# A decoder layer on eight cores: squares, input scaling and norm products put elsewhere in VectorE's queue

**Trace summary.** One profiled execution on the slowest core, in us unless ns is written; L12 is line 12 of the kernel. 1 busy time (PEld: TensorE's weight loads), 2 busy tenths in 40 slices (PEclk: granted clock), 3 DMA queues, 4 the chain that ended last, 5 costly groups with the idle time before them and its releaser, 6 DMA issues.

```text
span 1331.9 us, 21798 instructions; the slowest of 8 cores (1325.6 to 1331.9 us)
## 1 busy us (share of the span) xinstructions
PE 1225.8 (92%) x6760; PEld 647.1 (49%) x6760; DVE 853.8 (64%) x1544; ACT 654.0 (49%) x1093; POOL 266.1 (20%) x341
## 2 busy tenths in 40 slices
PE   2889899899999999998889998999999999999993
PEld 1333344344444555555555654555555555555552
DVE  4678888876675434435667776666666666666654
ACT  1789899766557434424455553222222222222554
POOL 3233443222255200010120110010010100100594
PEclk9999999899999999999999999999999999999997
DMA  9768783302100580071000462015060150600138
GB/s 121 100 104 116 93 118 43 47 4 32 18 1 1 93 224 1 1 104 24 0 1 1 57 97 38 1 17 79 1 95 2 13 83 1 87 10 1 42 64 148
DMA packets 56559, 69.46 MB, mean 52 GB/s; under 512 B 1920, under 2 KB 49152, under 8 KB 56448
## 3 DMA queue, kind: packets, MB, share of 16 engines
q0 software_dynamic: 45664, 51.13, 28.1%
q1 hardware_dynamic: 10784, 16.95, 5.6%
HBM read 110.80 MB, written 8.39 MB: 89 GB/s over the span
## 4 chain that ended last, share of the span: by engine, by line
PE 79%; DVE 9%; issue 4%; ACT 4%; DMA 2%; DVEq 0%; POOL 0%; ACTq 0%; POOLq 0%
PE ps L181 77%; DMA WS<-w_in 2%; DVE mx L1121 2%; PE ps L287 1%; DVE RX L496 1%; DVE RX L511 1%; DVE RX L523 1%; DVE XTB L540 1%; PE ps L291 1%; DVE XTB L1215 1%; ACT RX L427 1%; PE ps L996 1%; ACT WS L450 1%; DVE RX L1140 1%; ACT L799 0%
## 5 line engine op out<-in xcount | busy, mean ns | idle before, releaser
L181 PE MATMUL ps<-WS 128*128 128x410 bf16 (+1 forms) x1398 | 256.5, 338 | 6.9 <-DVE XTB L1061 3.4
L181 PE MATMUL ps<-WS,XTB 128*128 128x410 bf16 x1270 | 244.4, 339 | 9.5 <-DVE RX L1375 3.5
L1322 ACT ACTIVATE KVR<-ps,pvs 128x410 f32<-128x410 f32 x120 | 83.0, 692 | 288.4 <-PE ps L181 288.4
L181 PE MATMUL ps<-XTB,WS 128*128 128x416 bf16 (+2 forms) x1024 | 214.3, 361 | 7.4 <-DVE XTB L540 5.9
L181 PEld LDWEIGHTS ps<-WS 128*128 128x128 bf16 x1398 | 135.8, 98 | 116.0 <-issue 10.8
L181 PE MATMUL ps<-MIXR,WS 128*128 128x410 bf16 (+2 forms) x992 | 185.5, 333 | 0.5 <-DVE RX L911 0.5
L181 PEld LDWEIGHTS ps<-WS,XTB 128*128 128x128 bf16 x1270 | 123.8, 98 | 111.9 <-issue 16.7
L181 PE MATMUL ps<-TMP,WS 128*128 128x410 bf16 (+1 forms) x864 | 164.9, 337 | 3.0 <-DVE RX L1140 3.0
L181 PEld LDWEIGHTS ps<-XTB,WS 128*128 128x128 bf16 x1024 | 98.6, 99 | 108.1 <-issue 23.9
L1368 DVE TENSOR_TENSOR WS<-KVR,ps 128x410 bf16<-128x410 f32 x120 | 68.9, 575 | 108.1 <-ACT KVR L1327 108.1
L1375 DVE TENSOR_TENSOR RX<-ps,RX 128x410 f32<-128x410 f32 x240 | 131.2, 577 | 8.9 <-PE ps L181 6.7
(11 more groups left out here) (159 smaller groups left out, 1426.0 us busy)
## 6 DMA issues: line engine op xcount, KB each, us to landing
WS<-w_up POOLq DMA_DIRECT2D x24, 512.0 KB, 11.9
XTB<-xT POOLq DMA_DIRECT2D x22, 512.0 KB, 9.9
RX<-xT SPq DMA_DIRECT2D x5, 1640.0 KB, 22.7
y<-RX SPq DMA_DIRECT2D x16, 410.0 KB, 6.5
XTB<-w_down POOLq DMA_DIRECT2D x6, 1024.0 KB, 20.7
XTB<-xT POOLq DMA_DIRECT2D x10, 416.0 KB, 8.9
WS<-w_in POOLq DMA_DIRECT2D x8, 512.0 KB, 9.4
WS<-w_kv POOLq DMA_DIRECT2D x4, 1024.0 KB, 12.0
```

The lines of the kernel that those rows point to most:

```text
L181: ins = h.matmul(out, l, r, start=(i == 0), stop=(i == len(pairs) - 1))
L1322: h.activation(out=acc[k % 4], in_=PS[k % 3][:, 2:2 + TU], func=AF.Identity, scale=P("fcw", 48 + hc), bias=P("fcb", hc)).then_inc(s_aff, 1)
```

**Timings so far.**

| what | before |
|---|---|
| measured, median of 3 runs | 1332.23 us (1331.99 to 1333.09) |
| the profiled execution's own time | 1333.42 us |
| its span, slowest core | 1331.9 us |
| TensorE (PE) busy | 1225.8 us, 92% |
| VectorE (DVE) busy | 853.8 us, 64% |
| ScalarE (ACT) busy | 654.0 us, 49% |
| mean granted TensorE clock, by core | 0.98 to 0.983 |
| 250 to 412 us (own tiles): PE, DVE busy | 145.51, 112.78 us of 162 |
| 820 to 1310 us (FFN): PE, DVE busy | 486.46, 317.62 us of 490 |

**Task.**

```python
h = rms_norm(x, mix_norm_g)
lru_x, lru_gate, conf_a, conf_b = split(h @ w_in)
lru_x = causal_dwconv(lru_x, lru_conv_w, lru_conv_b)             # 4 taps
y_lru = rg_lru(lru_x, ...) * gelu(lru_gate)                      # gates r, i; scan over positions
c = causal_dwconv(conf_a * sigmoid(conf_b), conf_conv_w, ...)    # 31 taps
c = silu(layer_norm(c, ...))
x = x + concat([y_lru, c]) @ w_out

q = rms_norm(x, xa_norm_g) @ w_q
k, v = split(rms_norm(mem, mem_norm_g) @ w_kv)                   # 256 memory tokens
x = x + softmax(q @ k.T / 16) @ v @ w_o                          # 4 heads

g, u = split(rms_norm(x, ffn_norm_g) @ w_up)
x = x + (gelu(causal_dwconv(g, ...)) * u) @ w_down
return rms_norm(x, final_norm_g)
```

**Change tried.** No instruction is added or left out. The order of calls changes:

- TensorE, tile 11: the first `z` block of tile 12 comes behind the last gates `G` and the sum of squares `ss`, where it stood ahead of those gates.
- VectorE, own tiles: the squares of the tile after the next and the scaling of the next tile's input stand in four pieces between the gate products and scans; before, they stood in one piece around the last gate copy `gc`.
- VectorE, around tile 12: the scaled input of tile 12 comes ahead of the squares of tile 13, and `z` copies come later. The products of the memory's norm at tile 4 are split in three.
- Attention: the norm sum of position tile 2 stands inside the query projection of tile 1. Its norm products are taken between the copies of the transposed probabilities of tile 0; half of tile 3's go to the same place in tile 1. Before tile 4, the reciprocals and scalings of the probabilities come sooner.
- FFN: the eight norm products of tile 4 (norm 9) are divided 3, 3, 2 over the first three steps.

```diff
@@ pe_lru, tiles 0 to 11
                 pe_G(h, t, 2)
-                pe_Z(h, n, 0)
+                if n < OWN0:
+                    pe_Z(h, n, 0)
                 pe_G(h, t, 3)
...
                 pe_ss(h, RS_AT(t)[0])
+                if n == OWN0:
+                    pe_Z(h, n, 0)
                 pe_Z(h, n, 1)
@@ dve_lru, own tiles
                     dve_lx(h, t, 3)
+                    dve_xsq(h, t + 2, 0)
+                    dve_xsq(h, t + 2, 1)
                     dve_scan(h, t - 1, 1)
                     dve_cin(h, t, 1)
                     dve_st(h, t, 2)
+                    dve_xsq(h, t + 2, 2)
+                    dve_xsq(h, t + 2, 3)
                     dve_scan(h, t - 1, 2)
+                    dve_hT(h, t + 1, (0, 1))
                     dve_st(h, t, 3)
                     dve_cin(h, t, 2)
+                    dve_hT(h, t + 1, (2, 3))
                     dve_cin(h, t, 3)
...
                     dve_gc(h, n, 2)
-                    if n + 1 < NT:
-                        dve_hT(h, n + 1)
                     dve_gc(h, n, 3)
-                    if t + 3 < NT:
-                        for i in range(4):
-                            dve_xsq(h, t + 3, i)
@@ dve_lru, tiles 0 to 11
+                elif n < OWN0:
+                    dve_xsq(h, NX(t - 1), 2)
+                    dve_xsq(h, NX(t - 1), 3)
                 else:
-                    for i in (range(4) if t - 1 == 2 else (2, 3)):
-                        dve_xsq(h, NX(t - 1), i)
-                if n == OWN0:
                     dve_hT(h, OWN0)
-                if 7 <= t - 1 <= 10:
+                if t == 4:
+                    dve_mT(h, range(3))
+                if 7 <= t - 1 < 10:
                     dve_wg(h, 2 * t - 15)
                 dve_scan(h, t - 1, 0)
-                if t > 2:
+                if 2 < t and n < OWN0:
                     dve_zx(h, n, 0)
...
                     dve_xsq(h, nx, 0)
                     dve_xsq(h, nx, 1)
-                if t <= 2:
+                else:
+                    dve_xsq(h, NX(t - 1), 2)
+                    dve_xsq(h, NX(t - 1), 3)
+                    dve_wg(h, 7)
+                if t == 4:
+                    dve_mT(h, range(3, 6))
+                if t <= 2 or n == OWN0:
                     dve_zx(h, n, 0)
...
                 if n == OWN0:
-                    for j in range(3):
+                    for j in range(4):
                         dve_gc(h, n, j)
-                    dve_hT(h, n + 1)
-                    dve_gc(h, n, 3)
-                    for i in range(4):
-                        dve_xsq(h, nx, i)
@@ pe_att (act_att has the inverse norm at the same places)
-            pe_q(h, 1, range(8))
+            pe_q(h, 1, range(4))
+            h.wait_ge(s_xadd, 40)
+            pe_ssn(h, 2, 7)
+            pe_q(h, 1, range(4, 8))
...
-                pe_ssn(h, (2, 4, 6, 7, 8)[u], 7)
+                if u > 0:
+                    pe_ssn(h, (4, 6, 7, 8)[u - 1], 7)
@@ dve_att
-                late = u in (2, 3)
+                late = u in (0, 2, 3)
...
                         if u == 4:
                             dve_hn(h, n - 1, (2 * hh, 2 * hh + 1))
+                        elif u == 0:
+                            dve_hn(h, 2, (2 * hh, 2 * hh + 1))
+                        elif hh in (1, 2):
+                            dve_hn(h, 3, (2 * hh + 2, 2 * hh + 3))
...
-                    if u < 4 and m in (5, 6):
+                    if u < 3 and m in (5, 6):
                         dve_pn(h, u + 1, m - 5)
+                    if u == 3 and m in (5, 6):
+                        dve_pn(h, 4, m - 5)
+                        dve_rd(h, 4, m - 3)
+                    if u == 3 and m == 6:
+                        dve_pn(h, 4, 2)
...
                     dve_hn(h, 3, (2, 3))
                     evac_q(h, 2, (6,))
-                    dve_hn(h, 3, (4, 5))
-                    dve_hn(h, 3, (6, 7))
@@ dve_ffn
-                if s == 0:
-                    dve_hn(h, 9)
+                if s < 3:
+                    dve_hn(h, 9, range(3 * s, min(3 * s + 3, 8)))
```

More of the change, by code:

```diff
@@ L488, in dve_xsq @@
         def dve_xsq(h, n, i):
+            if n >= NT:
+                return
             W = TW[n]
@@ L531, in dve_lx, with dve_hT @@
             h.tensor_copy(out=lxb[g % 2][:, 0:W], in_=PS[3 + g % 3][:, 0:W]).then_inc(s_lxb, 1)
-        def dve_hT(h, t):
+        def dve_hT(h, t, part=range(4)):
+            if t >= NT:
+                return
             W = TW[t]
@@ L536, in dve_hT @@
             h.wait_ge(s_xsq, 4 * t + 4)
-            for i in range(4):
+            for i in part:
                 x_ = xT[t % 3][:, 2 * i:2 * i + 2, 0:W]
@@ L590, in dve_wg, with dve_mT @@
                             op0=ALU.mult).then_inc(s_wgD, 1)
+        def dve_mT(h, ks):
+            h.wait_ge(s_rsm, 1)
+            for k in ks:
+                h.scalar_tensor_tensor(out=mT[:, k, :], in0=mT0[:, k, :], scalar=P("gm", k), in1=rsm[:, :],
+                                       op0=ALU.mult, op1=ALU.mult).then_inc(s_mT, 1)
         def dve_lru(h):
@@ L675, in dve_lru @@
                 if t == 4:
[L676 to L679, removed]
+                    dve_mT(h, range(6, 8))
                 dve_lx(h, n, 0)
+                if t == 2:
+                    dve_xsq(h, nx, 0)
+                    dve_xsq(h, nx, 1)
                 dve_zx(h, n, 2)
@@ L990, in pe_T @@
                 h.wait_ge(s_xadd, 40)
-            if hh < 2 and u > 0:
-                h.wait_ge(s_lnn, ((0, 0), (4, 3), (6, 5), (6, 7), (6, 8))[u][hh])
+            if hh < 2:
+                h.wait_ge(s_lnn, ((2, 3), (4, 3), (6, 5), (6, 7), (6, 8))[u][hh])
             for mc in range(2):
@@ L1100, in act_att @@
             act_sq(h, 2, range(4, 8))
-            evac_q(h, 1, (1, 3, 5, 7))
+            evac_q(h, 1, (1, 3))
+            act_rsn(h, 2, 7)
+            evac_q(h, 1, (5, 7))
             for u in range(5):
@@ L1106, in act_att @@
                         evac_q(h, u + 1, (5 + hh,))
-                act_rsn(h, (2, 4, 6, 7, 8)[u], 7)
+                if u > 0:
+                    act_rsn(h, (4, 6, 7, 8)[u - 1], 7)
                 if u < 4:
@@ L1190, in dve_att @@
                         dve_max(h, u + 1, 3)
-                    if u < 4 and m in (5, 6):
+                    if u < 3 and m in (5, 6):
                         dve_pn(h, u + 1, m - 5)
+                    if u == 3 and m in (5, 6):
[3 more added lines that the diff above has]
+                        dve_pn(h, 4, 2)
                 if u < 3:
                     evac_q(h, u + 2, (0,))
-                if u < 4:
+                if u < 3:
                     dve_rd(h, u + 1, 2)
```

**Effect.** The kernel needs nearly the same time, 0.33% more.

| what | before | after |
|---|---|---|
| measured, median of the runs | 1332.23 us | 1338.55 us |
| ratio to before, 95% interval | | 1.0033 (1.0016 to 1.0049) |
| profiled execution's own time | 1333.42 us | 1339.47 us |
| its span, slowest core | 1331.9 us | 1337.9 us |
| TensorE busy | 1225.8 us | 1226.4 us |

Some executions are longer, with one die at a lower clock (one of after, 1404.96 us); the ratios leave them out, and so do all medians from here on, by which before has 1332.23 us and after 1337.88 us. The forecast was 1320.5 us. VectorE has the same 1544 instructions and is busy 6.3 us longer: some of them take longer than before.

The account below looks back on a forecast made before the run. TensorE, busy 92% of the span, was taken to bound the kernel. The terms: 1332.2 - 5 (own tiles) + 1 (first own tile) - 5 (attention) - 2.8 (FFN) = 1320.4 us; predicted 1320.5, range 1314 to 1328.

Parts of the forecast that it names:

- Splitting the memory's norm products in three: Memory products at tile 4: VectorE is full before and after, so the split changes nothing.
- Attention: Query projection and transposes: waits of 2.4, about 2.8 and about 1.2 us go, 1.5 come back; net 5 us won.
- The first own tile: Tile 12's z block: the 5.9 us wait becomes some 9 us idle, with gate products behind it; +1 us.
- The own tiles: Four gate-product waits, 8.1 us in all, go; later z copies cost 3; net about 5 us won.
- The FFN: First down projection: eight norm products cost 2.8 us, three in their place next to nothing; 2.8 us won.
- The way to slower that the forecast named: Own tiles: z copies 3 us late each, 12 us against 8.1 won; kernel 1336 us; slower had chance 0.06.

**Why the prediction was wrong.**

The forecast was 1320.5 us, 12 us faster; the kernel took 1338.55, 6.3 us slower (0.3% by the ratio, interval 0.16 to 0.49%). The main cause: VectorE's norm products, which read two inputs from SBUF, run in two places beside GpSimd work that reads SBUF, and in their new order they are held up there: one memory product took 5.8 us in place of 0.48, and pairs in attention up to 2.41 us in place of 1.19. With GpSimd held back in those two places, by one wait each, and nothing else changed, the kernel took 1326.43 us, where the kernel before took 1332.71 on the same chip. The forecast priced each moved instruction by its duration in the old place. Two of its gains were wrong besides: attention's without the overlap, and the FFN's.

The Trainium skill, page SBUF — State Buffer, section "Who interferes with whom", says that a VectorE instruction with two SBUF inputs contends with a GpSimd instruction that reads SBUF, as the second input comes through an interface that both share. The traces agree: a product took 5.8 us in place of 0.48, and a pair of others 2.41 in place of 1.19. The Trainium skill says on the same page, section "SBUF: two separate sides", that of such a pair the one that starts first has the interface for its whole instruction and the other waits. In the kernel before this fits: VectorE's last memory product was under way and GpSimd's first took 0.14 us longer. On the struck cores it doesn't: by the records VectorE's product had started first, and it waited for four instructions in a row.

Point by point:

- Splitting the memory's norm products in three was forecast to change nothing, since VectorE is full there before and after. This step failed: from tile 4's first gate to tile 5's it was 5.8 us more, 27.3 us in place of 21.5, on the struck cores (five of eight in the profile), and about 1 us more on two spared ones. In one piece the last product was still running when GpSimd began, and GpSimd's first product took 1.40 us in place of 1.26, no more. Of the two products left for the end the first started 0.57 us ahead of GpSimd's four and waited for them all. The slowest core sets the time, so it doesn't help that three cores escaped. With GpSimd waiting for the last product (0.56 us of its time) that stage fell from 27.3 to 22.0 us and the kernel took 1333.0 us.
- Attention was forecast to win 5 us and lost 5.4, the largest miss of all steps. The wait of 2.4 us ahead of the query projection did go. But the products between the copies of the transposed probabilities ran beside GpSimd's squares of tile 3, at 1.92 to 2.41 us a pair, TensorE idled through tile 0, and its clock fell from 1.00 to 0.74 of full speed in the 20 us there. With the squares held back the kernel took 1330.68 us. Even with both overlaps removed attention wins only 0.7 us of the 5 (182.8 us from the first scores to the FFN, against 183.5; 1.5 us by the median of all eight cores): that step was also counted too high by itself. The four pairs between the copies of tile 0 put back 2.5 us and not 1.5: the scores of tile 1 come 8.0 us after the first transpose, where it was 6.9 with a norm sum of 1.4 us in between. In tile 1 the wait of 2.76 us for transposed probabilities went as forecast, but half of tile 3's norm products now stand between the copies there, for which the forecast counted nothing; in the changed kernel waits of 0.64, 0.94, 1.01 and 0.92 us took its place. And ahead of tile 4's transposes the wait fell from 2.31 to 1.96 us, where 1.2 us were to go.
- The first own tile was forecast at +1 us with some 9 us of idle time, and cost 2.9. The direction and mechanism were right: the z block waits behind the sum of squares, whose squares come after the scaling, two scans and two gate products. TensorE idled 7.6 us and VectorE then 5.35 us for the z block behind it, at a granted clock of 0.81 over that stage, where it was 0.86. With z block and squares in the old order, on top of the two waits, the kernel took 2.1 us less. The size was off by 1.9 us.
- The own tiles were forecast to win 5 us and won 6.4. The waits for the gate product (8.1 us) went, but what came instead was other than the forecast said: 6.6 us of waits of the z block for the scaled input of its tile, not a late z copy. The idle time fell by only 3 us (130.1 - 120.25 against 123.6 - 116.77). The other 3.5 are TensorE busy less with the same work, at a granted clock of 1.00 and not 0.97, which the forecast didn't count. So its 5 us came close by luck.
- The FFN was forecast to win 2.8 and won 0.7, and not in the way forecast. Three norm products in place of eight were to cost next to nothing; instead the wait of 2.75 us for the additions became one of 1.28, one of 1.13 and one of 1.01 us, in the first three steps. All waits for additions in the FFN grew from 3.5 to 4.1 us. The stage is shorter since the first eight matmuls of the down projection took 1.56 us at a granted clock of 1.00, where they took 2.77 at 0.53.
- The way to slower that the forecast named (z copies 3 us late in every own tile, 1336 us in all) didn't happen: the own tiles became 6.4 us shorter. That the kernel came out near that time is chance.

A sign of such collisions stood in the trace before. Near the end of the own tiles, at 374.6 us, a scaling product, two inputs in SBUF, took 3.23 us beside GpSimd's products (min, median and max of its line, in ns):

```profile
L540 DVE TENSOR_TENSOR XTB<-XTB,RX x20: 1010/1015/3234, 254.1 to 379.6; 128x832 bf16<-128x832 bf16 x20
```

The forecast took the 3.82 us of an undisturbed block of four and never asked what GpSimd does at the new place. After the change the same line has no such case; its longest is 1.02 us. That is worth little: TensorE's wait there was 2.21 us, against 1.92 to 2.01 at the three other gate products.

**What to carry to other kernels.**

Before a VectorE instruction with two SBUF inputs is moved, look at GpSimd's timeline at the new place: its price there isn't its price at the old one. Where the two must meet, let GpSimd wait if it has slack; here 0.56 us of its time was worth about 5 us. An overlap that did no harm in the old order, as that of the memory products, may do harm in the new one. On several cores compare the same instruction on all of them: a largest duration twelve times the median on some cores, and not on others, was here a collision with another engine and not work. When work in front of a wait is divided over several steps, look whether each step has room for its part; here each of three parts left its own wait.

**What the runs showed of the hardware beyond this.**

- The VectorE product that met GpSimd's four back-to-back products waited for all four (5.79 us against 0.48), although it had started 0.57 us ahead of them by the records. Beside GpSimd's squares in attention both went on, slower: three of four pairs cost 0.7 to 1.2 us extra, the eight squares 2 us. In the kernel before, GpSimd's products began 0.28 us before the end of VectorE's last one, and only GpSimd's first took longer (1.40 us against 1.26). Why VectorE is held up in full in one case, in part in another and not at all in the third isn't shown by any run.
- Whether a core is struck is a matter of tenths of a microsecond. Core 1 and core 7 run the same instructions, and core 1 escaped: its GpSimd products began 1.4 us after VectorE's pair started, when the pair was done. In the profile of the kernel with attention as before six cores had the slow product, with only the squares held back three, with the scan's inputs held back none.
- Stalls cost twice here. In the own tiles 3.5 of the 6.5 us won came as clock (granted 0.97 before, 1.00 after), in attention 1.9 of the 5.2 us that the later squares gave back.
